# Two trunk layers of a diffusion backbone: root mean squares taken per token, weight splits moved ahead, last norm's order changed

## Chip, cores and metric

The kernel runs on one core of a Trainium2 chip. The metric is the device time of one execution in microseconds (us); the time before is the median of three runs. The engines are TensorE (PE, matrix products; its weight loads are listed as PEld), ScalarE (ACT), VectorE (DVE) and GpSimd (POOL); SyncE (SP) issues most loads.

## What is computed

All tensors are float32. 128 context tokens and 1,024 latent tokens, 1,024 features each, run through two layers with the same weights; each layer is a token mixer and a SwiGLU feed-forward, and a final norm gives the outputs. The norms are what the change touches.

```python
def _rms_norm(x, g):
    y = x * lax.rsqrt(jnp.mean(x * x, axis=-1, keepdims=True) + EPS)
    return y * g
def _modulate(h, shift, scale):
    return h * (1 + scale) + shift
...
for i in range(DEPTH):           # 2 layers
    h = _modulate(_rms_norm(x, norm1_g[i]), sh1, sc1)
    out = _chunk_mlp(h, ...) if i % 2 == 0 else _mla(h, ...)
    x = x + g1 * out
    h = _modulate(_rms_norm(x, norm2_g[i]), sh2, sc2)
    x = x + g2 * _swiglu(h, f_w_in[i], f_w_out[i])
y = _rms_norm(x, final_g)
```

## The kernel before

The residual `x` lies with features on partitions: 8 tiles of 128 x 1,152 (all tokens). Each float32 matrix product is made of three products of rounded parts: an operand `h` is split into `hhi` (rounded copy, made by ACT) and `hlo` (the difference, made by DVE), a weight unit `wraw` of 128 x 1,024 into `whi` and `wlo` in the same way, and PE adds hhi x whi, hlo x whi and hhi x wlo. Products run over three banks of 384 tokens.

Each engine has a program of its own, written out by hand and joined to the others by semaphore counts; there is no planner. Classes in the code: `Products` (PE), `Activations` (ACT, all of whose instructions carry line L963), `Elementwise` (DVE), `Moves` (POOL), `Loads` (SP). An engine that waits holds everything behind it in its own program.

A **boundary** is the stretch where a layer's last output products end and the next part's norm starts. There are three: mixer of layer 0 to its feed-forward (840 to 919 us of the span), feed-forward of layer 0 to attention (1694 to 1777 us), and the end, final norm and stores (from 3517 us; the tail). There the tokens go in three thirds of 384 columns, and a third's tiles in the groups (0, 1, 2), (3, 4, 5), (6, 7). Per third and in this order:

- `last_out_jobs` / `third_tile` (PE, L572): 6 products of 384 columns per tile, 48 a third; `third_out` (DVE, L1530) adds gate times product to `x`.
- `third_squares` (ACT): squares of `x`, the first into `acc`, the others into a ring of three slots; `third_sums` (POOL, L2093): seven additions into `acc`.
- `mean_square` (PE, L562): a product of a matrix of ones with `acc`, which leaves every token's sum on all 128 partitions; `third_root` (ACT): Sqrt of 128 x 384; `third_rstd` (DVE, L1539): its reciprocal, 128 x 384.
- `third_lo` and `third_norm`: DVE takes `tmp` = x * gain * rstd (L1553), ACT `hhi` = round(tmp + shift), DVE `hlo` (L1562).
- `third_in_jobs` (PE, L623): the products of the third with the next part's first two weight units; for each third all of unit 0, then all of unit 1, 24 products each. The split of these two units (ACT `whi`, DVE `wlo`, L1462) stands in both programs among the tiles of the second third.

After it PE goes on with the ordinary jobs (`parts`, L516) over all tokens. In the tail there is no `hhi`: DVE takes `yt` = x * final gain * rstd (`y_tiles`, L1622), PE transposes it (`turn`, L663) into two PSUM banks, ACT and DVE copy these in turn to `yst` (`y_rows`, L1632), and POOL issues the stores (L2183, L2185). The rotary tables `csk` that the attention starts with are loaded by POOL (L2131) into the buffers that the last `hlo` step frees.

The roots elsewhere in the kernel (`statistics`, L686, L677, L1481, L1490) are already taken per token in nine columns and spread by a diagonal.

## Time and profile before

| | before |
|---|---|
| median of 3 runs | 3604.93 us (3590.65 to 3611.07) |
| profiled execution, its own time | 3596.05 us |
| its span | 3594.5 us |
| granted clock of TensorE, mean over the span | 0.953 |
| PE busy | 3291.0 us, 92% |
| DVE busy | 1815.3 us, 51% |
| ACT busy | 930.2 us, 26% |
| POOL busy | 118.7 us, 3% |

"Busy" is time with an instruction at work; the chain of waits is the path that ended last, each piece followed back to what released it; a window lists the busy time of each engine in a stretch, with the clock that TensorE was granted in it (1.00 is full speed). In timelines and groups a row reads: engine, line, operation, output<-inputs, shape, count, and in brackets the idle time before it with its releaser.

### The profile page before, as it was taken

What the parts mean: (1) busy time and instruction counts of PE and PEld (TensorE: products, weight loads), DVE (VectorE), ACT (ScalarE), POOL (GpSimd) and SP (SyncE); (2) the same over time, 40 slices, a digit from 0 to 9 for tenths busy, and PEclk for the clock granted to TensorE, in tenths of its full rate; (3) what the DMA queues carried; (4) which work ended last, traced back from release to release, by engine and by line L of the source; (5) the groups of instructions that cost most, each with busy time, mean ns of one, the idle gap of its engine ahead of it and who ended that gap; (6) DMA issues with size and microseconds to landing.
All of it is one profiled execution on the core that took longest, in us unless ns stands there. A gap on an engine that the chain in (4) does not pass through costs nothing.

```text
span 3594.5 us, 48421 instructions
## 1 busy us (share of the span) xinstructions
PE 3291.0 (92%) x18911; PEld 3196.7 (89%) x18911; DVE 1815.3 (51%) x3047; ACT 930.2 (26%) x1204; POOL 118.7 (3%) x163
## 2 busy tenths in 40 slices
PE   6899999996999999999779788989969999999995
PEld 5898999996999999999779777878769999999995
DVE  5766787877432333323744556555554333333335
ACT  2322111113211111111412445463633111111112
POOL 0000000002000000000200000000000000000002
PEclk6999999998999999999889999999979999999998
DMA  6344433330111111111103101010001111111111
GB/s 201 101 140 122 132 101 101 113 101 25 47 41 41 41 41 47 41 41 38 45 22 121 59 26 39 14 33 26 13 12 36 42 41 41 41 41 41 41 41 53
DMA packets 272680, 210.37 MB, mean 59 GB/s; under 512 B 15102, under 2 KB 243756, under 8 KB 272572
## 3 DMA queue, kind: packets, MB, share of 16 engines
q1 hardware_dynamic: 260908, 163.50, 15.3%
q0 software_dynamic: 11664, 45.39, 3.6%
q8 instruction: 72, 1.18, 0.1%
q14 instruction: 36, 0.29, 0.0%
HBM read 185.10 MB, written 23.76 MB: 58 GB/s over the span
## 4 chain that ended last, share of the span: by engine, by line
PE 81%; DVE 9%; ACT 5%; issue 3%; DMA 1%; POOL 0%; SPq 0%; ACTq 0%; DVEq 0%; POOLq 0%
PE set L516 67%; PE set L900 4%; PE set L888 3%; PE turned L663 2%; ACT tmp L963 2%; DVE soft L2051 1%; PE set L572 1%; ACT pr L963 1%; DVE ptl L2067 1%; PE set L623 1%; DVE x L1530 1%; PE set L550 1%; PE set L714 1%; ACT pth L963 1%; DVE tmp L1553 1%
## 5 line engine op out<-in xcount | busy, mean ns | idle before, releaser
L516 PE MATMUL set<-hhi,whi 128*128 128x384 f32 x2904 | 676.7, 341 | 20.8 <-DVE hlo L1517 11.3
L516 PE MATMUL set<-hhi,wlo 128*128 128x384 f32 x2904 | 670.5, 339 | 0.0
L516 PE MATMUL set<-hlo,whi 128*128 128x384 f32 x2904 | 670.3, 339 | 0.0
L1721 DVE SCALAR_TENSOR_TENSOR x<-set,mod,x 128x128 f32<-128x128 f32 x744 | 413.4, 612 | 307.9 <-PE set L516 307.9
L516 PEld LDWEIGHTS set<-hhi,whi 128*128 128x128 f32 x2904 | 525.7, 190 | 25.3 <-issue 12.6
L516 PEld LDWEIGHTS set<-hlo,whi 128*128 128x128 f32 x2904 | 526.4, 190 | 0.0
L516 PEld LDWEIGHTS set<-hhi,wlo 128*128 128x128 f32 x2904 | 525.8, 190 | 0.0
L1462 DVE TENSOR_TENSOR wlo<-wraw,whi 128x1024 fp32r<-128x1024 f32 x211 | 257.3, 1221 | 480.3 <-ACT whi L963 451.1
L963 ACT ACTIVATE whi<-wraw 128x1024 fp32r<-128x1024 f32 x211 | 221.4, 1051 | 735.6 <-PE set L516 708.5
L963 ACT ACTIVATE tmp<-set 128x1152 f32<-128x1152 f32 x97 | 109.9, 1133 | 851.0 <-PE set L516 842.2
L516 PE MATMUL set<-ghi,whi 128*128 128x384 f32 x1296 | 297.1, 337 | 6.6 <-ACT tmp L963 6.2
L516 PE MATMUL set<-ghi,wlo 128*128 128x384 f32 x1296 | 296.2, 336 | 0.0
L516 PE MATMUL set<-glo,whi 128*128 128x384 f32 x1296 | 296.2, 336 | 0.0
L1820 DVE TENSOR_TENSOR tmp<-set,tmp 128x1152 f32<-128x1152 f32 x42 | 57.0, 1358 | 385.7 <-PE set L516 384.7
L516 PEld LDWEIGHTS set<-ghi,whi 128*128 128x128 f32 x1296 | 231.5, 188 | 7.5 <-ACT tmp L963 6.8
L516 PEld LDWEIGHTS set<-glo,whi 128*128 128x128 f32 x1296 | 232.0, 188 | 0.0
L516 PEld LDWEIGHTS set<-ghi,wlo 128*128 128x128 f32 x1296 | 232.0, 188 | 0.0
L963 ACT ACTIVATE ghi<-tmp 128x1152 fp32r<-128x1152 f32 (+1 forms) x64 | 70.7, 1108 | 585.9 <-DVE tmp L1820 506.5
L1703 DVE SCALAR_TENSOR_TENSOR pa<-adu,cond,pa 128x256 f32<-128x256 f32 x336 | 135.1, 482 | 0.0
L963 ACT ACTIVATE pth<-turned 128x512 fp32r<-128x512 f32 (+2 forms) x200 | 96.6, 513 | 139.1 <-PE turned L663 137.8
L2093 POOL TENSOR_TENSOR acc<-acc,tmp 128x384 f32<-128x384 f32 x63 | 65.9, 1048 | 1964.0 <-ACT tmp L963 1957.1
L900 PE MATMUL set<-pth,vh 128*128 128x256 f32 (+1 forms) x328 | 103.2, 315 | 29.4 <-DVE ptl L2067 29.4
(214 smaller groups left out, 4069.7 us busy)
## 6 DMA issues: line engine op xcount, KB each, us to landing
wraw<-in_f_w_in SPq DMA_DIRECT2D x176, 256.0 KB, 3.0
adu<-in_ada_w SPq DMA_DIRECT2D x48, 512.0 KB, 6.4
wraw<-in_f_w_out SPq DMA_DIRECT2D x88, 256.0 KB, 2.8
wraw<-in_a_w_in SPq DMA_DIRECT2D x64, 256.0 KB, 4.6
v_scratch<-vst POOLq DMA_DIRECT2D x16, 576.0 KB, 3.1
vld<-v_scratch POOLq DMA_DIRECT2D x16, 576.0 KB, 4.3
q_scratch<-tmp POOLq DMA_DIRECT2D x16, 576.0 KB, 3.5
aldr<-in_ada_w SPq DMA_DIRECT2D x8, 1024.0 KB, 9.0
```

Of the source, the lines that this page charges most:

```text
L516: last = nc.tensor.matmul(ps[:, b, 0:cols], w, m[:, b * cols:(b + 1) * cols], start=(i == 0 and p == 0), stop=(i == n - 1 and p == 2))
L550: last = nc.tensor.matmul(ps[t][:, b, 0:CH], w, m[:, n, b * CH:(b + 1) * CH], start=(n == 0 and p == 0), stop=(n == DT - 1 and p == 2))
L572: last = nc.tensor.matmul(out, w, m[:, a, third(t)], start=(a == 0 and p == 0), stop=(a == 1 and p == 2))
L663: last = nc.tensor.transpose(k.tps[b][0:src.shape[-1], n * width:n * width + rows], src, k.ident[0:rows, 0:rows])
L888: last = nc.tensor.matmul(ps[:, bank, 0:n], q[:, c], key[:, lo:lo + n], start=p == 0, stop=p == len(passes) - 1)
L900: last = nc.tensor.matmul(ps[:, 2, 256:256 + n], v[:, b, h, :], m, start=(i == 0 and p == 0), stop=(i == len(blocks) - 1 and p == 2))
L963: return self.nc.scalar.activation(out, in_, func, **kw)
L1462: self.nc.vector.tensor_tensor(o, i, h, ALU.subtract).then_inc(k.lo_done, 1)
L1703: r = v.scalar_tensor_tensor(out, w, x, out, ALU.mult, ALU.add)
L1721: last = v.scalar_tensor_tensor(dst, src, k.mod[:, gate + n, c:c + 1], dst, ALU.mult, ALU.add)
L1820: self.free(self.nc.vector.tensor_tensor(k.tmp[:, 1, :].rearrange("p (b c) -> p b c", b=BANKS), ps[:, :, 0:CH], k.tmp[:, 0, :].rearrange(" ...
L2093: g.tensor_tensor(k.acc[:, third(t)], k.acc[:, third(t)], k.tmp[:, 2, third(a % 3)], ALU.add).then_inc(k.sq3_used, 1)
```

## The change

All three boundaries are rewritten.

- **Early splits.** The two weight units that `third_in_jobs` uses are split while the second third's outputs come in, between their groups, into two buffers of their own (`early`). PE works through them interleaved: unit 1 follows unit 0 by two feature tiles within a third.
- **Roots per token.** `token_sums` (PE) multiplies 128-token blocks of `acc` with one column of ones: three columns, one value a token. ACT takes Sqrt of 128 x 3, and DVE in `diagonal` the reciprocal of 128 x 3 and the product of the identity with it, 128 x 384; `spread` (PE) multiplies ones with these diagonals, and ACT copies the result to `rstd`. These replace the product of ones with `acc`, the root and the reciprocal of 128 x 384.
- **Tables and slots.** A root of a spare 64-byte tile `pre` ahead of the first squares loads the Sqrt table there; the ring of squares has six slots.
- **Last third.** POOL multiplies x by rstd (eight operations, three slots), ACT scales by the gain and adds the shift, ACT rounds to `hhi`, and DVE subtracts. Before, DVE did the first step and the last.
- **Tail.** ACT multiplies `x` by the final gain next to each square; PE transposes before the root is there (third 0 between the last third's first and second group of output products); the root's reciprocal is applied per token, in three columns, at the copies out of PSUM. The last third's squares are summed by DVE (`y_sums`), not by POOL.
- In the feed-forward of layer 0 and in the attention, ACT's first split after the boundary now stands ahead of its first read of a product.

```diff
+    def token_sums(self, t, summed=None):
...
+        for j in range(3):
+            last = nc.tensor.matmul(k.tps[b][:, j:j + 1], k.acc[:, (3 * t + j) * P:(3 * t + j + 1) * P],
+                                    k.ones[:, 0:1], start=True, stop=True)
...
+    def spread(self, t):
+
+        k, nc, b = self.k, self.nc, self.T.odd()
+        self.eng.wait_ge(k.t_free[b], self.T.half())
+        self.eng.wait_ge(k.dg3_ready, 3 * self.N + t + 1)
+        for j in range(3):
+            last = nc.tensor.matmul(k.tps[b][:, j * P:(j + 1) * P], k.ones[:],
+                                    k.acc[:, (3 * t + j) * P:(3 * t + j + 1) * P], start=True, stop=True)
...
-                if t and g == 1:
-                    self.mean_square(t - 1)
+                if to_y and t == 2 and g == 0:
+                    self.y_turns(0, 0)
+                    self.y_turns(0, 1)
+                if not to_y and t == 2 and g == 0:
+                    self.spread(0)
+            if t == 1:
+                self.token_sums(0)
...
+            for n in range(DT + 2):
+                for u in range(2):
+                    m = n - 2 * u
+                    if not 0 <= m < DT:
+                        continue
...
+                    wh, wl = (k.early[u][:, p, m * P:(m + 1) * P] for p in range(2))
...
+                if t == 0 and n == 2:
+                    self.token_sums(1)
+                if t == 0 and n == 5:
+                    self.spread(1)
+                if t == 1 and n == 3:
+                    self.spread(2)
             if t == 0:
-                self.mean_square(2)
+                self.token_sums(2)
...
-    def third_root(self, t):
+    def token_root(self, t):
 
         k, b = self.k, self.T.odd()
         self.eng.wait_ge(k.t_done, self.T.at(1))
-        self.act(k.rstd[:, third(t)], k.tps[b][:, 0:CH], ACT.Sqrt, scale=1.0 / D, bias=k.eps[:, 0:1]
+        self.act(k.rv[:, 3 * t:3 * t + 3], k.tps[b][:, 0:3], ACT.Sqrt, scale=1.0 / D, bias=k.eps[:, 0:1]
...
+    def spread(self, t):
+
+        k, b = self.k, self.T.odd()
+        self.eng.wait_ge(k.t_done, self.T.at(1))
+        self.act(k.rstd[:, third(t)], k.tps[b][:, 0:CH]).then_inc(k.rc3_ready, 1)
+        self.eng.wait_ge(k.rc3_ready, 3 * self.N + t + 1)
+        self.act(k.pre[:], k.eps[:], ACT.Sqrt).then_inc(k.t_free[b], 1)
...
+    def last_third_norm(self, shift):
+
+        k, a = self.k, self.eng
+        for n in range(DT + 1):
+            if n < DT:
+                a.wait_ge(k.xr_ready, 8 * self.N + n + 1)
+                if n >= 3:
+                    a.wait_ge(k.lo3_ready, 24 * self.N + 16 + n - 2)
+                self.act(k.tmp[:, 0, third(n % 3)], k.tmp[:, 3, third(n % 3)], ACT.Identity,
+                         scale=k.gain[:, n, 1:2], bias=k.mod[:, shift + n, 1:2]).then_inc(k.m3_ready, 1)
+            if n > 0:
+                a.wait_ge(k.m3_ready, 8 * self.N + n)
+                self.act(k.hhi[:, n - 1, third(2)], k.tmp[:, 0, third((n - 1) % 3)]).then_inc(k.hi3_ready, 1)
...
     def boundary(self, shift, doubled):
 
+        self.act(self.k.pre[:], self.k.eps[:], ACT.Sqrt)
         for trio in TRIOS:
             self.third_squares(0, trio)
+        self.third_squares(1, TRIOS[0])
+        self.early_split(0, doubled)
+        self.third_squares(1, TRIOS[1])
+        self.early_split(1)
+        self.third_squares(1, TRIOS[2])
+        self.token_root(0)
+        self.third_squares(2, TRIOS[0])
+        self.spread(0)
+        self.third_norm(0, shift, 0, 2)
+        self.third_squares(2, TRIOS[1])
+        self.third_norm(0, shift, 2, 4)
+        self.third_squares(2, TRIOS[2])
+        self.third_norm(0, shift, 4, 5)
+        self.token_root(1)
+        self.third_norm(0, shift, 5, DT)
+        self.spread(1)
+        self.third_norm(1, shift, 0, 4)
+        self.token_root(2)
+        self.third_norm(1, shift, 4, DT)
+        self.spread(2)
+        self.last_third_norm(shift)
...
+    def y_squares(self, t, trio):
...
+            self.act(dst, k.x[:, n, third(t)], ACT.Square).then_inc(k.sq3_ready, 1)
+            if t == 2 and n == 0:
+                self.eng.wait_ge(k.t_done, self.y_turned)
+            self.act(k.yt[:, t % 2, n, :], k.x[:, n, third(t)], scale=k.vecs[:, V_FG + n:V_FG + n + 1]
+                     ).then_inc(k.g3_ready, 1)
...
+    def last_boundary(self):
+
+        k = self.k
+        self.act(k.pre[:], k.eps[:], ACT.Sqrt)
+        self.y_turned = self.T.at(1 + 6)
+        for trio in TRIOS:
+            self.y_squares(0, trio)
+        for trio in TRIOS:
+            self.y_squares(1, trio)
+        self.token_root(0)
+        self.y_rows(0, 0)
+        self.y_rows(0, 1)
+        for trio in TRIOS:
+            self.y_squares(2, trio)
...
-    def third_rstd(self, t):
-
-        k, b = self.k, self.T.odd()
+    def diagonal(self, t):
...
-        self.nc.vector.reciprocal(k.rstd[:, third(t)], k.rstd[:, third(t)]).then_inc(k.rc3_ready, 1)
+        self.T.step(2)
+        r = k.rv[:, 3 * t:3 * t + 3]
+        v.reciprocal(r, r).then_inc(k.rv3_ready, 1)
+        self.eng.wait_ge(k.rv3_ready, 3 * self.N + t + 1)
+        v.tensor_tensor(k.acc[:, third(t)].rearrange("p (b c) -> p b c", c=P),
+                        k.ident[:].unsqueeze(1).to_broadcast([P, 3, P]),
+                        r.unsqueeze(2).to_broadcast([P, 3, P]), ALU.mult).then_inc(k.dg3_ready, 1)
...
+    def last_third_lo(self):
+
+        k = self.k
+        for n in range(DT):
+            self.eng.wait_ge(k.hi3_ready, 24 * self.N + 16 + n + 1)
+            self.nc.vector.tensor_tensor(k.hlo[:, n, third(2)], k.tmp[:, 0, third(n % 3)],
+                                         k.hhi[:, n, third(2)], ALU.subtract).then_inc(k.lo3_ready, 1)
...
         for trio in TRIOS:
             self.third_out(gate, 0, trio)
         self.third_out(gate, 1, TRIOS[0])
+        self.early_split(0, doubled)
         self.third_out(gate, 1, TRIOS[1])
-        self.third_rstd(0)
+        self.early_split(1)
         self.third_out(gate, 1, TRIOS[2])
-        shift += layer * ADA
+        self.third_out(gate, 2, TRIOS[0])
+        self.diagonal(0)
         self.third_lo(0, shift, 0, 3)
-        self.third_out(gate, 2, TRIOS[0])
-        self.third_lo(0, shift, 3, 6)
         self.third_out(gate, 2, TRIOS[1])
-        self.third_lo(0, shift, 6, DT + 2)
-        self.third_rstd(1)
+        self.third_lo(0, shift, 3, 5)
         self.third_out(gate, 2, TRIOS[2])
-        self.third_lo(1, shift, 0, 3)
-        self.split(double=doubled)
-        self.third_lo(1, shift, 3, 6)
-        self.split()
+        self.third_lo(0, shift, 5, 7)
+        self.diagonal(1)
+        self.third_lo(0, shift, 7, DT + 2)
+        self.third_lo(1, shift, 0, 6)
+        self.diagonal(2)
         self.third_lo(1, shift, 6, DT + 2)
-        self.third_rstd(2)
-        self.third_lo(2, shift, 0, DT + 2)
+        self.last_third_lo()
...
+    def y_sums(self):
+
+        k = self.k
+        acc = k.acc[:, third(2)]
+        for n in range(1, DT):
+            self.eng.wait_ge(k.sq3_ready, 24 * self.N + 16 + n + 1)
+            if n > 1:
+                self.eng.wait_ge(k.sqv_used, n - 1)
+            self.nc.vector.tensor_tensor(acc, acc, square_slot(k, 14 + n - 1), ALU.add).then_inc(k.sqv_used, 1)
...
+    def last_boundary(self, gate):
+
+        for t in range(2):
+            for trio in TRIOS:
+                self.third_out(gate, t, trio)
+        self.third_out(gate, 2, TRIOS[0])
+        self.y_rstd(0)
+        self.y_rows(0)
+        self.third_out(gate, 2, TRIOS[1])
+        self.third_out(gate, 2, TRIOS[2])
+        self.y_sums()
+        for t in (1, 2):
+            self.y_rstd(t)
+            self.y_rows(t)
...
+        g.wait_ge(k.rc3_ready, 3 * self.N + 3)
+        for n in range(DT):
+            if n >= 3:
+                g.wait_ge(k.m3_ready, 8 * self.N + n - 2)
+            g.tensor_tensor(k.tmp[:, 3, third(n % 3)], k.x[:, n, third(2)], k.rstd[:, third(2)], ALU.mult
+                            ).then_inc(k.xr_ready, 1)
...
```

Places in the programs, as instructions of one engine in program order. VectorE at the first boundary, from the outputs (`x`) of thirds 0 and 1 (first row) on; before:

```order
L1530 SCALAR_TENSOR_TENSOR x<-set,mod,x 128x384 x6
L1539 RECIPROCAL rstd<-rstd 128x384
L1530 SCALAR_TENSOR_TENSOR x<-set,mod,x 128x384 x2
L1553 SCALAR_TENSOR_TENSOR tmp<-x,gain,rstd 128x128
L1553 SCALAR_TENSOR_TENSOR tmp<-x,gain,rstd 128x256
L1553 SCALAR_TENSOR_TENSOR tmp<-x,gain,rstd 128x128
L1553 SCALAR_TENSOR_TENSOR tmp<-x,gain,rstd 128x256
L1553 SCALAR_TENSOR_TENSOR tmp<-x,gain,rstd 128x128
```

and now (`early_82`, `early_83` hold the splits of the two units):

```order
L1679 SCALAR_TENSOR_TENSOR x<-set,mod,x 128x384 x3
L1611 TENSOR_TENSOR early_82<-wraw,early_82 128x1024
L1679 SCALAR_TENSOR_TENSOR x<-set,mod,x 128x384 x3
L1611 TENSOR_TENSOR early_83<-wraw,early_83 128x1024
L1679 SCALAR_TENSOR_TENSOR x<-set,mod,x 128x384 x5
L1689 RECIPROCAL rv<-rv 128x3
L1691 TENSOR_TENSOR acc<-ident,rv 128x384
L1707 SCALAR_TENSOR_TENSOR tmp<-x,gain,rstd 128x128
L1707 SCALAR_TENSOR_TENSOR tmp<-x,gain,rstd 128x256
L1707 SCALAR_TENSOR_TENSOR tmp<-x,gain,rstd 128x128
```

The splits stand between the groups of outputs of the second third, three more outputs come ahead of the root's place, and in that place stand two short steps for a reciprocal of 128 x 384.

GpSimd, first boundary and on to the load for the attention; before:

```order
L120 COMPARE_AND_BRANCH
L2093 ISA
L2093 TENSOR_TENSOR acc<-acc,tmp 128x384 x42
L2131 DMA csk<-in_rope 128x2x1152
L2132 DMA cin<-in_cache_ckv 128x2x256
```

and now:

```order
L125 COMPARE_AND_BRANCH
L2262 ISA
L2262 TENSOR_TENSOR acc<-acc,tmp 128x384 x21
L2274 TENSOR_TENSOR tmp<-x,rstd 128x384 x8
L2262 TENSOR_TENSOR acc<-acc,tmp 128x384 x21
L2274 TENSOR_TENSOR tmp<-x,rstd 128x384 x8
L2307 DMA csk<-in_rope 128x2x1152
```

Each boundary's additions are now followed by eight multiplications for its last third, which stand ahead of the next boundary's additions and, at the second, of the load of `csk`.

VectorE in the tail, to its end; before:

```order
L1530 SCALAR_TENSOR_TENSOR x<-set,mod,x 128x384 x6
L1539 RECIPROCAL rstd<-rstd 128x384
L1530 SCALAR_TENSOR_TENSOR x<-set,mod,x 128x384 x2
L1622 SCALAR_TENSOR_TENSOR yt<-x,vecs,rstd 128x384 x8
L1530 SCALAR_TENSOR_TENSOR x<-set,mod,x 128x384 x6
L1539 RECIPROCAL rstd<-rstd 128x384
L1530 SCALAR_TENSOR_TENSOR x<-set,mod,x 128x384 x2
L1622 SCALAR_TENSOR_TENSOR yt<-x,vecs,rstd 128x384 x8
L1632 COPY yst<-turned 128x512 x2
L1539 RECIPROCAL rstd<-rstd 128x384
L1622 SCALAR_TENSOR_TENSOR yt<-x,vecs,rstd 128x384 x8
L1632 COPY yst<-turned 128x512 x4
```

and now:

```order
L1679 SCALAR_TENSOR_TENSOR x<-set,mod,x 128x384 x11
L1775 RECIPROCAL rv<-rv 128x3
L1785 TENSOR_SCALAR yst<-turned,rv 128x512 x3
L1679 SCALAR_TENSOR_TENSOR x<-set,mod,x 128x384 x5
L1767 TENSOR_TENSOR acc<-acc,tmp 128x384 x7
L1775 RECIPROCAL rv<-rv 128x3
L1785 TENSOR_SCALAR yst<-turned,rv 128x512 x3
L1775 RECIPROCAL rv<-rv 128x3
L1785 TENSOR_SCALAR yst<-turned,rv 128x512 x3
```

The 24 multiplications by the gain are gone from here, the seven additions of the last third have come, and the copies out of PSUM carry the product with the reciprocal.

## Rows read from the trace of the kernel before

**Rows 1.** Windows of core 0: length, busy by engine, TensorE clock, DMA share, GB/s.
```profile
874.00:891.00 17.00, 0.00 (x0) 0.00 (x0) 13.34 (x27) 9.11 (x19) 6.01 (x6) 0.59 0.00 0
891.00:894.00 3.00, 2.93 (x9) 2.96 (x10) 2.96 (x4) 1.46 (x3) 1.82 (x2) 0.50 0.58 170
...
935.00:1120.00 185.00, 185.00 (x1069) 185.00 (x1068) 62.47 (x85) 26.05 (x25) 0.00 (x0) 1.00 0.14 43
```

**Rows 2.** Chain of waits, first boundary: start us, length us, engine and line.
```profile
858.97 1.35 ACT tmp L963 x3
...
860.34 1.28 ACT L963
861.63 0.59 ACT rstd L963
...
889.59 1.23 DVE wlo L1462
...
902.69 2.56 DVE rstd L1539
...
919.46 10.57 PE set L516 x61
```

**Rows 3.** Timeline of VectorE, first boundary: start, length, instruction, idle before.
```profile
854.12 1.67 DVE L1530 SCALAR_TENSOR_TENSOR x<-set,mod,x 128x384 f32<-128x384 f32 x3 [1.75 <-PE set L572]
...
878.29 2.06 DVE L1562 SCALAR_TENSOR_TENSOR hlo<-tmp,mod,hhi 128x128 fp32r<-128x128 f32 x6
...
892.02 1.36 DVE L1562 SCALAR_TENSOR_TENSOR hlo<-tmp,mod,hhi 128x384 fp32r<-128x384 f32 x1
...
912.79 1.67 DVE L1562 SCALAR_TENSOR_TENSOR hlo<-tmp,mod,hhi 128x384 fp32r<-128x384 f32 x3
```

**Rows 4.** Timeline of GpSimd, first boundary.
```profile
850.82 12.41 POOL L2093 TENSOR_TENSOR acc<-acc,tmp 128x384 f32<-128x384 f32 x11 [0.15 <-POOL acc L2093]
...
890.05 2.91 POOL L2093 TENSOR_TENSOR acc<-acc,tmp 128x384 f32<-128x384 f32 x2 [4.30 <-ACT tmp L963]
```

**Rows 5.** Groups by line and shape, VectorE: busy us, mean ns, idle before.
```profile
L1539 DVE RECIPROCAL rstd<-rstd 128x384 f32<-128x384 f32 x9 | 23.0, 2553 | 27.1 <-ACT rstd L963 27.1
...
L1490 DVE TENSOR_TENSOR acc<-ident,rv 128x1152 f32<-128x1152 f32 x4 | 5.4, 1359 | 1.1 <-ACT rv L963 1.1
...
L1481 DVE RECIPROCAL rv<-rv 128x9 f32<-128x9 f32 x5 | 1.1, 215 | 0.2
```

**Rows 6.** Timeline of TensorE in the attention part, a spread by diagonals.
```profile
2682.02 4.18 PE L677 MATMUL set<-acc,ones 128*128 128x128 f32 x18 [2.31 <-DVE acc L1490]
```

**Rows 7.** Timeline of ScalarE, end of the first boundary.
```profile
915.34 1.13 ACT L963 ACTIVATE tmp<-set 128x1152 f32<-128x1152 f32 x1 [0.51 <-PE set L623]
916.37 1.05 ACT L963 ACTIVATE whi<-wraw 128x1024 fp32r<-128x1024 f32 x1
```

**Rows 8.** Chain of waits, second boundary.
```profile
1769.88 5.63 DMA csk<-in_rope
...
1776.97 14.37 PE set L516 x72
```

**Rows 9.** Chain of waits, tail.
```profile
3522.10 8.66 PE set L572 x48
...
3539.29 5.73 DVE yt L1622 x8
...
3568.46 4.32 DVE yt L1622 x8
3573.53 3.80 PE turned L663 x16
```

**Rows 10.** Timeline of ScalarE, tail.
```profile
3539.32 0.94 ACT L963 ACTIVATE tmp<-x 128x384 f32<-128x384 f32 x2 [3.58 <-DVE x L1530]
...
3580.65 0.60 ACT L963 ACTIVATE yst<-turned 128x512 f32<-128x512 f32 x1 [0.75 <-PE turned L663]
```

**Rows 11.** Timeline of TensorE, tail: a burst that waited for VectorE.
```profile
3539.34 0.57 PE L572 MATMUL set<-ghi,whi 128*128 128x384 f32 x1 [2.01 <-DVE x L1530]
```

More of the change, by code:

```diff
@@ L109, in third, with square_slot @@
     return slice(t * CH, (t + 1) * CH)
+def square_slot(k, a):
+    return k.tmp[:, 2 + a // 3 % 2, third(a % 3)]
 def third_parts(t):
@@ L190, in __init__ @@
         self.adu, = region(late + 2 * UNIT * 4 + 2 * TOK * 4, ("adu", [P, 2, UNIT], F32))
+        self.early = region(late + 2 * UNIT * 4 + 2 * TOK * 4, ("early0", [P, 2, UNIT], F32R))
+        self.early += region(late, ("early1", [P, 2, UNIT], F32R))
+        self.pre = place("pre", [P, 1], F32, pre_at)
         keys = [P, CT, KEYS]
@@ new lines, in boundary @@
+        self.spread(1)
[4 more added lines that the diff above has]
+        self.last_third_norm(shift)
+        self.N += 1
+    def y_squares(self, t, trio):
+        k, J = self.k, self.J
+        J.step()
+        self.eng.wait_ge(k.freed[J.odd(-1)], J.half(-1) + 1)
+        for n in trio:
+            a = 7 * t + n - 1
+            if n == 0:
+                dst = k.acc[:, third(t)]
+            else:
+                dst = square_slot(k, a)
+                if a < 20:
+                    self.eng.wait_ge(k.sq3_used, 21 * self.N + a - 5)
+                else:
+                    self.eng.wait_ge(k.sqv_used, 1)
+            self.act(dst, k.x[:, n, third(t)], ACT.Square).then_inc(k.sq3_ready, 1)
[3 more added lines that the diff above has]
+                     ).then_inc(k.g3_ready, 1)
@@ L1220, in ffn @@
             self.norm(layer * ADA + SH2)
-        self.gate()
-        self.split()
+            self.gate()
+            self.split()
+        else:
+            self.split()
+            self.gate()
         with repeat(self.eng, FT // 2 - 1, (self.J, 12), (self.U, 6), (self.A, 2)):
@@ L1233, in ffn @@
             return
[L1234 to L1244 removed]
+        self.last_boundary()
     def wide(self, dst):
@@ L2169, in program @@
         T.step(50 * (HEADS // 2))
+        for t in range(2):
+            self.third_sums(t, 1, DT)
         for t in range(3):
-            self.third_sums(t, 1, DT)
-        T.step(2)
-        for t in range(3):
-            if t == 1:
-                T.step()
-            T.step(6)
+            T.step(1 + 6)
             for b in range(3):
```

198 lines of the change are left out of this document (101 added, 97 removed).

## The prediction

> **What bounds the kernel now.** I read the page first: TensorE is busy 92% of the span, so a change on the other engines can only be worth something where TensorE waits. The 40 slices show where: around slice 10, around slice 19, and the last. These are the three boundaries, so I read the windows, the chain of waits and the timelines of each engine there.
>
> In the middle of a normal stretch TensorE has no gap, a granted clock of 1.00, and a product every 185.00/1069 = 0.173 us; in the first boundary it stands still for all of 874 to 891, and the first products after it run at a clock of 0.50, 2.93/9 = 0.33 us each [rows 1]. (1.00 and 0.50 are the levels 2.4 and 1.2 GHz.) The chain of waits says why: squares, a table load, the root, and later the weight split `wlo`, for which the whole of TensorE's program waits [rows 2]. VectorE is nearly full in that time; what it does takes three reciprocals of 2.55 us [rows 5] and, where GpSimd is adding at the same time, steps that last 1.36 us, not 0.6 [rows 3]; GpSimd's own addition then takes 2.91/2 = 1.46 us, not 12.41/11 = 1.13 [rows 4]. These two slow each other down. The tail is a chain through VectorE: gains, reciprocal, gains, turns [rows 9].
>
> **The first boundary, step by step.** Until the first outputs of the second third, 854.12 + 1.67 = 855.8 [rows 3], nothing on VectorE changes. Then it waits for the first early split: three squares 1.35 [rows 2], the rounded copy 1.05 [rows 7], the difference 1.23 [rows 2], and 0.4 for GpSimd at work beside it (half of 1.36 less 0.61): 859.8. Outputs of 1.67: 861.5. The second split, the same 4.0: 865.5. Two outputs 1.04: 866.6; the last third's first group 1.67: 868.2. The diagonal is a reciprocal of 0.2 [rows 5] and a third of a 1.36 us product, with fixed cost 0.55: 869.0. `spread` is three products of two passes each, six by 4.18/18 = 0.23 [rows 6]: 870.4. The copy on ScalarE costs what the root cost, 0.59 [rows 2]: 871.0. Before, the roots were ready at 861.63 + 0.59 and a reciprocal of 2.55, 864.8 [rows 2, 5]. So the norm of the first third starts **6.2 us later**.
>
> That third's norm ends at 878.29 + 2.06 = 880.35 [rows 3], 15.55 after its roots, with eight outputs of 4.5 us within; its own work is 11.1. Now five outputs (2.8) and the next diagonal (0.8) lie within, and GpSimd adds beside it without a stop, which I price at five additions by 0.55: 2.7. Together 17.4: it ends at 888.4. `spread` for the second third stands on TensorE behind the products of the first six tiles, whose `hlo` is done at 887.1: six products 1.05, `spread` 1.4, copy 0.6 make 890.2. The second third costs what the last one cost before, from the end of its reciprocal, 902.69 + 2.56 = 905.25, to 912.79 + 1.67 = 914.46 [rows 2, 3], that is 9.2, and the diagonal of 0.8: 900.2; the roots of the last third are there at 899.7.
>
> The last third is now a chain through GpSimd: eight multiplications, for which no row stands, between 1.13 and 1.46 us each by its additions [rows 4]; I take 1.3, since VectorE works beside most of them: 10.4, to 910.1. The last tile then needs two ScalarE steps of 0.6 and a difference of 0.61: **911.9, against 914.46**. So of the saved reciprocals and splits only 2.6 us are left at this point.
>
> What resumes is different too. Before, TensorE still had unit 1 of the last third to do after the last `hlo` and came to the ordinary jobs at 919.46 [rows 2]. With the interleaving only 12 products (2.1 us) are left, but these jobs now wait for ScalarE: last `hhi` at 911.3, 0.9 if products of this stretch run at the low clock, the split 1.05 [rows 7], a table load of 1.28 [rows 2], and the read of the product set 1.13 [rows 7], which frees the set: 915.7. **Gain 3.7 us.** Bounds: if GpSimd's steps take 1.46 throughout and VectorE loses as much again, the end comes 5 later, a loss of 1.4; without any mutual slowing 2.7, 1.4 and what the spreads lose are returned, a gain of 9.4.
>
> The table load is one place where a page speaks. In the rows the load lasts 1.28 us, and the root starts 0.01 after its end [rows 2]. The Trainium skill, "ScalarE: Activation LUTs", section "What ACT_TABLE_LOAD costs", gives about 1.28 us and a drain of about 1.38 us, 2.66 us a switch; by that the resume would come 1.4 later and the gain here would be 2.3. The trace shows no drain, and I go by the trace.
>
> **The second boundary.** The same work, but what resumes last is another thing: the attention's jobs wait for the load of `csk`, issued when the last `hlo` frees its buffer, 5.63 us long, and the jobs start at 1776.97, 7.1 us after that load began [rows 8]. It begins as late as before behind the last `hlo`, whichever engine computed it, so of the two gains only the earlier `hlo` counts, 2.6 less the low-clock 0.9: **about 2 us** (bounds: 3 lost by the same slowing, 7.7 gained without it).
>
> **The tail.** The products of the first outputs, 3522.10 + 8.66 = 3530.8, stay [rows 9]. ScalarE now does a square and a gain per tile, 0.47 each [rows 10], and ends the second third at 3537.3; root and reciprocal 0.2 each. VectorE has no reciprocal and no gain, so the burst that began at 3539.34 after 2.01 us of waiting [rows 11] no longer waits; TensorE does 18 products (3536.8) and six turns of third 0, whose copies free two banks in turn, 1.8 us a pair: 3542.9. The last 30 products at 0.175: 3548.2. VectorE's outputs, ScalarE's last two squares and gains, and the last additions on VectorE (0.61 each, behind the squares) end at 3553.2; then turns and copies of the second third 5.7, the sums 1.4 (as a spread), root and reciprocal with handovers 0.6, and the last six turns 4.2, less what overlaps: about 3564.5 for the last copy, against 3580.65 + 0.60 = 3581.25 [rows 10]. Removed from the chain are the gains, 5.73 and 4.32 us and one more like the first [rows 9], and most of three reciprocals; what eats it is the additions, the turns ahead of the last products and the wait of the second third's root behind all of ScalarE's squares. **16 us earlier** (12 if products run at the low clock, 19 if turns hide). Stores and the end follow the last copy as before.
>
> The early load of the root's table and the split moved ahead of the gate cost nothing where ScalarE waits for outputs; if that wait were gone, 1.28 and 1.05 us a boundary would return. Six ring slots let ScalarE run ahead and cost nothing.
>
> **Sum.** 3.7 + 2 + 16 = 22 us off the profiled execution: 3596.05 - 22 = 3574. The four times known of the kernel before average 3600.7, 4.65 above that execution, so 3578.
>
> **Rivals.**
>
> A: the mutual slowing costs nothing, since GpSimd's operands lie elsewhere or the steps miss each other. For it: the steps beside the 12.41 us of additions were not all slow; against: [rows 3, 4]. Then 9.4 + 7.7 + 17 = 34: 3567.
>
> B: TensorE's work now comes in small bursts, tile by tile. If it gets the low level through each boundary, the 144 products of a boundary take 0.33 us, the spreads wait behind them, and both boundaries give back what they gained; the tail gives 14. 3587. For it: 0.59 over the idle stretch and 0.50 behind it [rows 1]; against: the gaps become short. The Trainium skill, "TensorE: Matmul & The Clock Gate", section "HAM oscillation — how this bites in real kernels", describes bursts of products between waits that stay at the low clock; by it the time would be the one of this case.
>
> C, slower: the low level holds in all three stretches, and TensorE becomes the bound. Products could begin at 874; 48 a third by 0.33 and the sums between them give 926 for the ordinary jobs, with the first of these slow as well 927.5, so 8 us lost at each boundary. In the tail 30 products lose 4.7 and the turns 5 of the 16. Net 16 - 6 = 10 lost: 3611. It decides once TensorE's 16 us a third exceed the other engines' 11 or so; against it is that the products after 891 soon ran at full speed.
>
> D: the change does not do what it says. The order of the instructions shows the splits and the table load moved; it would fail only if the early weights arrived late, and the chain before names no load ahead of these splits [rows 2]. No chance of its own.
>
> **Chances.** Forecast 0.60, A 0.15, B 0.18, C 0.07. A measurement of this kernel tells about 0.5%, 18 us, from no change. Faster by more: 0.55 of the forecast's 0.60, all of A, 0.03 of B: 0.73. Within: 0.05, B's other 0.15, and 0.03 of C: 0.23. Slower: 0.04 of C, where the tail gains nothing. The range leaves out C and the ends of A and B: gains of 39 to 7 us, 3561 to 3594; the forecast's own range is 3570 to 3586.
>
> **What would show it.** In the new profile: roots of the first third ready some 6 us later than before, the norm of the last third 2 to 3 us earlier, ordinary jobs at about 916 and 1775, no reciprocal of 2.55 us, TensorE fed between 874 and 891, the last copy 21 to 22 us earlier. I am wrong if steps of VectorE beside GpSimd take 0.6 (A), if products between 874 and 912 take 0.33 (B, C), or if the tail's gain is under 12.

## The result, and the profile after

The changed kernel takes **3561.84 us**, the median of eight executions (3559.54 to 3567.78). The kernel before, in eight executions beside them, takes 3589.83 us (3574.26 to 3611.07). The ratio is 0.9916, 95% interval 0.9888 to 0.9943: some 20 to 40 us less. The profiled execution took 3561.70 us with a span of 3560.2.

The two profiled executions differ by 34.35 us, and one can say where. Each boundary is counted here from its first output product to the first ordinary product behind it, the tail from its first output product to the end, the feed-forward of layer 1 by the piece that its 4,464 products make in the chain of waits (the 1.7 us between it and the tail are counted with the attention):

| us | before | after | forecast gain | gain in this pair |
|---|---|---|---|---|
| up to the first boundary | 840.1 | 835.9 | 0 | 4.3 |
| first boundary | 79.2 | 79.5 | 3.7 | -0.3 |
| feed-forward of layer 0 | 775.6 | 775.6 | 0 | 0 |
| second boundary | 82.1 | 79.5 | 2 | 2.6 |
| attention | 947.0 | 952.2 | 0 | -5.2 |
| feed-forward of layer 1 | 790.4 | 774.0 | 0 | 16.4 |
| tail | 80.1 | 63.5 | 16 | 16.6 |

The tail did what was forecast, the boundaries nearly nothing, and half of the gain lies in a stretch that the change does not touch. Nor does the change touch the stretch of the attention that lost: from its first product of scores to its last weighted sum, with the columns of [rows 1], before and after:

```profile
2011.50:2633.70 622.20, 555.10 (x3389) 492.54 (x3388) 353.63 (x643) 331.77 (x535) 12.92 (x24) 0.95 0.08 23
```
```profile
2003.80:2632.80 629.00, 563.12 (x3389) 499.71 (x3388) 353.81 (x643) 331.95 (x535) 12.98 (x25) 0.94 0.07 23
```

The products are the same, and the clock is a little lower. In all the traces of this document this stretch takes 616 to 630 us, by and large the shorter the higher its clock (0.97 to 0.94); two single executions can differ by 14 us there.

Now the first boundary. The chain of waits of the changed kernel there; it answers to [rows 2]:

```profile
868.30 5.20 PE set L612 x18
...
889.33 0.50 ACT rstd L1018
...
899.11 2.34 POOL tmp L2274 x2
...
906.42 9.12 PE set L672 x42
915.53 9.53 PE set L533 x55
```

The ordinary jobs start at 915.53; all times here are 2.8 us earlier than on the axis of before, since the first outputs came at 843.70 and not 846.47. In the windows, with the columns of [rows 1]:

```profile
871.00:888.00 17.00, 13.61 (x56) 12.29 (x55) 14.96 (x32) 7.07 (x19) 5.54 (x5) 0.75 0.00 0
888.00:891.00 3.00, 3.00 (x21) 3.00 (x20) 1.70 (x5) 1.19 (x3) 0.00 (x0) 1.00 0.00 0
```

TensorE, idle for 17 us before, is now fed (13.61 of 17), in bursts and at a clock of 0.75. And the timeline of VectorE, which answers to [rows 3]:

```profile
855.37 1.46 DVE L1611 TENSOR_TENSOR early<-wraw,early 128x1024 fp32r<-128x1024 f32 x1 [2.38 <-ACT early L1018]
...
868.86 2.06 DVE L1707 SCALAR_TENSOR_TENSOR tmp<-x,gain,rstd 128x128 f32<-128x128 f32 x6 [2.33 <-ACT rstd L1018]
...
873.52 1.67 DVE L1679 SCALAR_TENSOR_TENSOR x<-set,mod,x 128x384 f32<-128x384 f32 x3 [1.94 <-PE set L612]
...
875.77 1.49 DVE L1716 SCALAR_TENSOR_TENSOR hlo<-tmp,mod,hhi 128x128 fp32r<-128x128 f32 x2
...
886.50 2.06 DVE L1716 SCALAR_TENSOR_TENSOR hlo<-tmp,mod,hhi 128x128 fp32r<-128x128 f32 x6
...
910.17 1.03 DVE L1726 TENSOR_TENSOR hlo<-tmp,hhi 128x384 fp32r<-128x384 f32 x2 [0.73 <-ACT hhi L1018]
```

The norm of the first third starts at 868.86 (forecast 871.0 - 2.8 = 868.2) and ends at 888.56 (forecast 885.6). Five pairs of half steps in it last 1.4 to 1.5 us, where 0.74 is normal, and at 873.52 VectorE has waited 1.94 us for outputs: their 18 products stand on TensorE behind the first spread and took 5.20 us, 0.29 each. GpSimd's additions beside the five pairs and its multiplications, against [rows 4], and ScalarE behind them, against [rows 7]:

```profile
875.83 3.68 POOL L2262 TENSOR_TENSOR acc<-acc,tmp 128x384 f32<-128x384 f32 x3 [7.31 <-ACT tmp L1018]
881.75 2.29 POOL L2262 TENSOR_TENSOR acc<-acc,tmp 128x384 f32<-128x384 f32 x2 [2.23 <-ACT tmp L1018]
899.11 9.40 POOL L2274 TENSOR_TENSOR tmp<-x,rstd 128x384 f32<-128x384 f32 x8 [15.07 <-ACT rstd L1018]
```
```profile
911.52 1.28 ACT L1018 ACT_TABLE_LOAD   x1
914.01 1.14 ACT L1018 ACTIVATE tmp<-set 128x1152 f32<-128x1152 f32 x1 [1.20 <-PE set L672]
```

A multiplication takes 9.40/8 = 1.18 us. The Silu table is loaded at 911.52 and costs nothing: ScalarE then waits 1.20 us for TensorE. The last `hlo` is there at 910.17 + 1.03 = 911.20.

At the second boundary the load of `csk` stands last, as in [rows 8]:

```profile
1763.40 5.61 DMA csk<-in_rope
...
1770.46 14.26 PE set L533 x72
```

The tail's chain and its last copy answer to [rows 9, 10]; no reciprocal of 2.55 us and no gain of VectorE is left in it:

```profile
3504.40 10.70 PE set L612 x60
3515.66 3.25 PE set L612 x18
3524.12 5.22 PE set L612 x30
3535.81 3.93 PE turned L718 x16
```
```profile
3546.47 0.69 ACT L1018 ACTIVATE yst<-turned,rv 128x512 f32<-128x512 f32 x1 [0.75 <-PE turned L718]
```

The last copy ends at 3547.16. The forecast, 3564.5 after first outputs whose 48 products began at 3522.10 [rows 9], is 3546.8 on this axis, where they began at 3504.40. The steps ahead of it fit as well: the first 18 products of the last third end at 3518.91 (forecast 3519.1 on this axis), the turns at 3524.12 (3525.2), the last 30 products at 3529.34 (3530.5).

### The profile page after: what moved, and what is told of

Its sections match the earlier page's. It is cut to its first block, busy times and chain, and to the rows that moved or that the text cites. A ratio compares the mean times of both kernels' runs of the same rounds, so it can differ in the third digit from the quotient of the medians.

```text
span 3560.2 us, 48620 instructions
## 1 busy us (share of the span) xinstructions
PE 3291.7 (92%) x18983; PEld 3197.4 (90%) x18983; DVE 1791.7 (50%) x3023; ACT 949.7 (27%) x1256; POOL 132.5 (4%) x172
## 4 chain that ended last, share of the span: by engine, by line
PE 83%; DVE 8%; ACT 5%; issue 3%; DMA 1%; POOL 0%; SPq 0%; ACTq 0%; DVEq 0%; POOLq 0%
PE set L533 67%; PE set L955 4%; PE set L943 3%; PE turned L718 2%; ACT tmp L1018 2%; PE set L612 2%; DVE soft L2220 1%; ACT pr L1018 1%; PE set L928 1%; DVE ptl L2236 1%; PE set L916 1%; PE set L567 1%; PE set L769 1%; DVE x L1679 1%; ACT pth L1018 1%
```

## Experiments

The runs below were timed in four later sessions. The kernel before took 3598.89, 3593.39, 3599.57 and 3593.87 us beside them, and 3589.83 beside the changed kernel, which was timed only then; a difference of a few us to the changed kernel's 3561.84 is therefore not shown by the times alone.

### Is the second feed-forward slow by chance or by program?

The chain of waits of the kernel before has one piece for each feed-forward, 4,464 products each; the first, and the second:

```profile
919.46 773.78 PE set L516 x4464
```
```profile
2722.35 790.40 PE set L516 x4464
```

The changed kernel has 773.78 and 774.05. I ran the kernel before once more, unchanged.

> The kernel before, unchanged, once more. In its first profiled execution the 4,464 products of the second feed-forward took 790.4 us, in the first feed-forward 773.8, with a granted clock of 1.00 in both. Theory 1 (the 16.4 us belong to that execution, not to the program): the second feed-forward takes another time now, between 774 and 790, while both boundaries (79.4 us from the last split to the ordinary jobs at the second) and the tail (81.8 us after the last ordinary product) take what they took, within 1 us. Rival (the program before is slower there, by where its tiles lie): 790 again in the second, 774 in the first.

Measured: 3599.23 us (ten executions, 3578.95 to 3614.2), and in its trace

```profile
927.92 773.78 PE set L516 x4464
```
```profile
2723.91 788.89 PE set L516 x4464
```

788.89 again: not the chance of one execution, so Theory 1 falls. The starts of the products stand 173.3 ns apart on the mean in the first feed-forward and 176.7 in the second, from beginning to end, at a granted clock of 1.00 in both. In the traces of before, the shorter runs of products in the mixer and the attention have now one of these paces, now the other, and at times a third between them, 174.7; in those of the changed kernel and three variants of it every long stretch had 173.3.

The change has one edit that touches every product: the tile `pre` pushes `hhi`, `hlo`, `ghi`, `glo` 64 bytes on. I made that edit alone in the kernel before,

```diff
-        rest = top[0] + 63 & ~63
+        rest = (top[0] + 63 & ~63) + 64
```

> The kernel before with one edit: every tile behind the small ones (hhi, hlo, ghi, glo and all that share their place) lies 64 bytes further, as in the changed kernel; no instruction is added or moved. In the trace of before long runs of products go at one of two paces, 173.3 or 176.7 ns each, at a granted clock of 1.00; the changed kernel and its variants show 173.3 only. Theory 2 (the place of the tiles decides whether the slower pace can occur): only 173.3 here, times close together, and the whole near 3583, that is 3599 less 16. Rival (the instructions around it decide: the early splits, the order of ScalarE's split and gate): 176.7 in the second feed-forward again, near 3599, spread over 30 us.

and took it back in the changed kernel:

```diff
-        pre_at = top[0] + 63 & ~63
-        rest = pre_at + 64
+        pre_at = top[0] + 28
+        rest = top[0] + 63 & ~63
...
-        self.pre = place("pre", [P, 1], F32, pre_at)
+        self.pre = nc.alloc_sbuf_tensor_at("pre", [P, 1], F32, offset=pre_at)
```

> The changed kernel with one edit: the spare tile lies in the gap behind the last small tile, so that hhi, hlo, ghi, glo lie where they lay before; no instruction is added or moved. Theory 2: the pace of 176.7 ns comes back in some stretches, times spread over 20 to 30 us, and the median rises by some 10 to 17 us, to 3572 to 3579. Rival: 3562 and 173.3 ns as before.

Measured: the kernel before with the shift 3581.33 us (ten, 3575.14 to 3584.16), the changed kernel without it 3584.17 us (ten, 3571.7 to 3593.31). The kernel before took 3593.39 beside them; the ratios are 0.997 (0.995 to 0.999) and 0.9968 (0.9945 to 0.999). Windows of 600 us in both feed-forwards, first of the shifted kernel before, then of the changed kernel unshifted:

```profile
1000.00:1600.00 600.00, 600.00 (x3463) 600.00 (x3462) 205.40 (x272) 84.20 (x80) 0.00 (x0) 1.00 0.14 42
2800.00:3400.00 600.00, 600.00 (x3463) 600.00 (x3463) 205.38 (x272) 84.19 (x80) 0.00 (x0) 1.00 0.14 42
```
```profile
1000.00:1600.00 600.00, 600.00 (x3399) 600.00 (x3398) 204.01 (x271) 83.51 (x80) 0.00 (x0) 1.00 0.14 41
2800.00:3400.00 600.00, 600.00 (x3464) 600.00 (x3463) 206.32 (x275) 84.06 (x80) 0.00 (x0) 1.00 0.14 42
```

3463 products in 600 us are 173.3 ns each; 3399 are 176.5. Without the shift the slow pace is back, in the first feed-forward this time, and the changed kernel is 22 us slower, more than was expected (19.5 us between the two traces: 14.9 in the first feed-forward, 6.5 ahead of the first boundary). With it the kernel before gains 12 us here. **So the place of these tiles, not the moved work, gave the 16 us of the second feed-forward.** Three more runs asked what about the place.

```diff
-        rest = top[0] + 63 & ~63
+        rest = (top[0] + 63 & ~63) + 128
```

> The kernel before with hhi, hlo, ghi, glo and their neighbours moved by 128 bytes, not 64. Before, these tiles begin at 64 beyond a multiple of 128 bytes; moved by 64 they begin at a multiple of 128, and the pace of 176.7 ns was gone. Theory 2a (what counts is a start at a multiple of 128): moved by 128 they are off it again, the 176.7 ns come back in some stretches, times spread over 20 to 30 us with a median of 3590 to 3600. Theory 2b (only that one place was bad, by its distance from the weights): 173.3 ns throughout, near 3581.

```diff
-        top = [16640]
+        top = [16704]
```

> The kernel before with every tile moved by 64 bytes, the weights' parts whi and wlo among them, so that all distances between tiles stay. Theory 2c (the distance between the moving parts and the weights, or other tiles, makes the slower pace): 176.7 ns comes back in some stretches, 3590 to 3600 with a spread of 20 to 30 us. Theory 2d (the place itself of hhi, hlo, ghi, glo, 109,760 and on, makes it): 173.3 ns throughout, 3572 to 3583.

```diff
-        self.hhi, self.hlo, self.ghi, self.glo = region(
-            rest, ("hhi", wide, F32R), ("hlo", wide, F32R),
-            ("ghi", [P, 2, TOK], F32R), ("glo", [P, 2, TOK], F32R))
-        mid = rest + 2 * DT * TOK * 4
+        mid = rest + 2 * DT * TOK * 4 + 64
+        self.hhi, self.hlo = region(rest, ("hhi", wide, F32R), ("hlo", wide, F32R))
+        self.ghi, self.glo = region(mid, ("ghi", [P, 2, TOK], F32R), ("glo", [P, 2, TOK], F32R))
```

> The kernel before with hhi and hlo where they lay and 64 bytes of gap behind them, so that ghi, glo and what shares their place lie 64 bytes further. If the place of hhi and hlo makes the slower pace, it comes back in some stretches (3590 to 3600, spread over 20 to 30 us); if the place of ghi and glo, or of what follows them, makes it, 173.3 ns throughout and 3572 to 3583.

Measured: 128 bytes 3575.86 us (3569.87 to 3577.27; ratio 0.9928, 0.9901 to 0.9955), both feed-forwards at 173.3, so Theory 2a falls:

```profile
2800.00:3400.00 600.00, 600.00 (x3464) 600.00 (x3463) 205.40 (x272) 84.69 (x81) 0.00 (x0) 1.00 0.14 42
```

All tiles together by 64: 3593.94 us (3581.75 to 3609.16; ratio 1.0002, 0.9976 to 1.0028), as before. Its second feed-forward goes at the pace in between, 174.7 ns on the mean:

```profile
2727.37 779.96 PE set L516 x4464
```
```profile
2800.00:3400.00 600.00, 600.00 (x3437) 600.00 (x3436) 205.31 (x272) 84.16 (x80) 0.00 (x0) 1.00 0.14 42
```

`ghi` and what follows alone: 3587.22 us (3581.2 to 3592.95; ratio 0.9959, 0.9932 to 0.9985), between the two. So neither a multiple of 128 bytes nor the place of the moving parts alone decides. What fits all five placements is the distance of the moving parts from tiles ahead of them, which grows by 64 or 128 bytes in the edits that removed the slower paces and stays when all tiles move.

The trace of the third run says more. The mixer has seven runs of some 144 products on `ghi` and `glo` (x144 in the chain) and 31 runs of 50 to 72 products on `hhi` and `hlo`. Where only `ghi` and what follows had moved, all seven runs on `ghi`, `glo` go at 173.3 to 173.7 ns, but 19 of the 31 on `hhi`, `hlo` at 174.7 or 176.7:

```profile
418.66 25.26 PE set L515 x144
447.43 12.85 PE set L515 x72
...
665.10 25.23 PE set L515 x144
```

In the four traces with every tile at the old distance 12 of 28 runs on `ghi`, `glo` are slower, as this one in the kernel before, again:

```profile
419.16 25.70 PE set L516 x144
```

In the eleven traces with all of these tiles moved no run of either kind goes at 174.7 or 176.7. This points to the distance of each product's own moving part; seven runs are few. From which tile the distance counts (the weights are among those ahead), and why a run takes one pace or another, stays open.

### The tail alone

The changed kernel with the tail of before (`mean_square`, `third_root`, `third_rstd`, `y_tiles` and the old `y_rows`, `third_squares` and seven POOL additions for all three thirds):

```diff
-        self.last_boundary()
+        for trio in TRIOS:
+            self.third_squares(0, trio)
+        for t in (1, 2):
+            self.third_squares(t, TRIOS[0])
+            self.third_squares(t, TRIOS[1])
+            self.third_root(t - 1)
...
```

> The changed kernel with the tail of the kernel before (sums by a product of ones over 384 columns, three roots and reciprocals of 128x384, gains on VectorE, turns behind the reciprocal); both inner boundaries stay as changed. Theory 1: the tail takes 81.8 us again, not 65.2, so the whole is 16.6 over the changed kernel, about 3578; the boundaries stay at the changed kernel's times. Rival (most of the gain of 28 us lies in the boundaries and what follows them): under 10 over the changed kernel.

Measured: 3579.28 us (seven, 3574.8 to 3580.73), 17.4 over the changed kernel; its tail takes 79.4 us against 63.5. The tail is worth what it was forecast to be.

### What holds the boundaries

GpSimd's additions cut to 8 columns:

```diff
-            g.tensor_tensor(k.acc[:, third(t)], k.acc[:, third(t)], square_slot(k, a), ALU.add
+            g.tensor_tensor(k.acc[:, t * CH:t * CH + 8], k.acc[:, t * CH:t * CH + 8], square_slot(k, a)[:, 0:8], ALU.add
```

> The changed kernel with GpSimd's additions of squares cut to 8 columns of each 384 (all but 24 of the 1,152 tokens get a wrong root), so GpSimd hardly works while VectorE norms the first third. Theory (VectorE's steps last 1.36 to 1.5 us beside GpSimd, 0.6 to 0.74 alone): no step of 1.4 us left in the first third, which then takes 16 us after its roots, not 19.7, and the ordinary jobs start 2 to 3 us sooner at each boundary. Rival (these steps are slow because ScalarE reads the same tiles): the 1.4 us steps stay.

Measured, one execution: 3554.28 us. VectorE's timeline in the first third:

```profile
871.99 2.06 DVE L1707 SCALAR_TENSOR_TENSOR tmp<-x,gain,rstd 128x128 f32<-128x128 f32 x6 [2.33 <-ACT rstd L1018]
...
878.79 0.75 DVE L1716 SCALAR_TENSOR_TENSOR hlo<-tmp,mod,hhi 128x128 fp32r<-128x128 f32 x2
879.58 0.75 DVE L1707 SCALAR_TENSOR_TENSOR tmp<-x,gain,rstd 128x128 f32<-128x128 f32 x2
880.33 0.75 DVE L1716 SCALAR_TENSOR_TENSOR hlo<-tmp,mod,hhi 128x128 fp32r<-128x128 f32 x2
...
886.21 2.06 DVE L1716 SCALAR_TENSOR_TENSOR hlo<-tmp,mod,hhi 128x128 fp32r<-128x128 f32 x6
```

No 1.4 us step is left, and the third takes 886.21 + 2.06 - 871.99 = 16.3 us, not 888.56 - 868.86 = 19.7. The boundaries take 73.8 and 76.1 us, not 79.5 and 79.5; counted from VectorE's first output, so without the first 27 products, which the trace of the changed kernel has 1.5 us slower at a lower clock, 67.4 and 70.4, not 71.7 and 73.8. The two engines do slow each other; the Trainium skill, "SBUF — State Buffer", section "Who interferes with whom", has the rule: a VectorE step that reads two tiles from SBUF contends with GpSimd's reads. The trace agrees: the steps of 1.4 us read two SBUF tiles and ran while GpSimd read.

The last third back on VectorE:

```diff
-        self.last_third_norm(shift)
+        self.third_norm(2, shift, 0, DT)
...
-        self.last_third_lo()
+        self.third_lo(2, shift, 0, DT + 2)
```

> The changed kernel, but the last third of both inner boundaries is normed as before: VectorE multiplies by gain and root, ScalarE rounds, VectorE subtracts; GpSimd's eight multiplications are gone. Theory: the chain GpSimd-ScalarE-ScalarE-VectorE is the longer one: from the copied roots to the last hlo 12.1 us with it, 9.2 without, so each boundary ends 2 to 3 us sooner and the whole takes 3556 to 3558. Rival (TensorE is the bound of the last third, since it has 42 products left when the fourth hlo of it arrives): no change, 3562 within 1.

Measured: 3556.93 us (four, 3553.78 to 3558.79), 4.9 less; boundaries of 74.7 and 77.5 us. The edit of the last third was a loss: the chain over three engines is longer than the two steps that it took from VectorE.

The order of the two units:

```diff
-            for n in range(DT + 2):
-                for u in range(2):
-                    m = n - 2 * u
-                    if not 0 <= m < DT:
-                        continue
+            for n in range(2 * DT):
+                for u, m in (divmod(n, DT),):
```

> The changed kernel, but within each third TensorE does all of weight unit 0 and then all of unit 1, as before, where the change lets unit 1 follow by two tiles. My step in the prediction: interleaving leaves 12 products behind the last hlo where 24 to 33 were left, 2 us or more a boundary; so 4 us over the changed kernel, 3566, and the ordinary jobs start 2 us later at the first boundary. Rival (TensorE has 42 products left when the third hlo of the last third arrives, and works without a gap from there, so that the order does not matter): 3562 within 2.

Measured: 3566.5 us (four, 3555.36 to 3568.13), boundaries of 82.3 and 81.0 us, 2.8 and 1.5 longer. The median fits my step, the spread is too wide to be sure; from VectorE's first output the first boundary takes 74.5 us, where three traces with the interleaving have 70.2 to 71.7, the second 75.4, where they have 73.8 to 75.6.

Both early splits late:

```diff
         self.third_squares(1, TRIOS[0])
-        self.early_split(0, doubled)
         self.third_squares(1, TRIOS[1])
-        self.early_split(1)
         self.third_squares(1, TRIOS[2])
...
         self.third_squares(2, TRIOS[2])
+        self.early_split(0, doubled)
+        self.early_split(1)
```

> The changed kernel with both early splits behind the last outputs of the last third, on ScalarE and VectorE; PE starts the products of the first third only then. Theory: the early place costs VectorE two waits of 2.4 us, so the norm of the first third starts some 5 us sooner without them, but the products start later and TensorE has more left at the end: 1 to 3 us worse at each boundary, 3564 to 3568. Rival (the early splits only cost): 2 to 4 us better, 3555 to 3559.

Measured: 3563.11 us (four, 3559.53 to 3566.34), 1.3 more than the changed kernel and within its own spread. Neither side: where the splits were put, they gain next to nothing.

Roots of whole rows at the inner boundaries:

```diff
-                    self.token_sums(1)
-                if t == 0 and n == 5:
-                    self.spread(1)
-                if t == 1 and n == 3:
-                    self.spread(2)
+                    self.mean_square(1)
...
-        self.diagonal(0)
+        self.third_rstd(0)
```

> The changed kernel with the roots of the two inner boundaries taken as before (product of ones with the sums, root and reciprocal of 128x384, no diagonals); the tail keeps the roots per token. Theory: a diagonal and a spread cost 0.8 on VectorE, 1.6 on TensorE and 0.5 on ScalarE, and the spreads of the second and third third wait behind products, so that against a reciprocal of 2.55 us little is won: 3560 to 3565. Rival (VectorE is what the boundary runs at, and three reciprocals take 5.3 us more of it): 4 to 5 us later at each boundary, 3570 to 3572.

Measured: 3560.36 us (four, 3558.88 to 3562.68): the same. At the inner boundaries the diagonals win nothing over reciprocals of 2.55 us.

### A faster version

Two more edits lie in what the traces show. VectorE's first split of the attention stands behind the wait for `csk`, though it does not need it; and VectorE stands idle 2.4 us ahead of each early split, since ScalarE squares first.

```diff
+        self.split()
         J.step()
         self.eng.wait_ge(k.freed[self.J.odd(-1)], self.J.half(-1) + 1)
         dve.wait_ge(k.rope_loaded, 16)
-        self.split()
```

> The changed kernel with the last third on VectorE again and, at the start of the attention, VectorE's split of the first weight unit put ahead of its wait for the table csk. Theory: at the second boundary the ordinary jobs wait 7.1 us for the load only because the split stands behind the wait; without it they start some 4 us sooner, and the whole is 3552 to 3554. Rival (the rotation that needs the table is needed by TensorE at once): the wait turns up again a few products later, 3557.

```diff
-        self.third_squares(1, TRIOS[0])
         self.early_split(0, doubled)
-        self.third_squares(1, TRIOS[1])
+        self.third_squares(1, TRIOS[0])
         self.early_split(1)
+        self.third_squares(1, TRIOS[1])
```

> As the kernel with the split first, and ScalarE takes each early split ahead of the squares of the group of outputs that it followed. Theory: in the changed kernel VectorE stands idle for 2.4 us ahead of each early split, while ScalarE squares and splits; both waits go, and each boundary ends up to 4 us sooner: 3545 to 3550. Rival (VectorE then waits for outputs of TensorE, which are no faster): the time stays at that of the kernel with the split first, within 1.

Measured: 3547.09 us (four, 3543.63 to 3549.98) with the split first, second boundary 73.0 us, not 77.5. The two profiled executions, 3553.78 and 3549.89, differ by 3.9 us, all of it there; that the rest of the 9.8 us between the medians, of four executions each, is the edit's is not shown. With the splits ahead of the squares as well **3543.9 us** (four, 3534.05 to 3546.59; ratio to the kernel before 0.9864, 0.9826 to 0.9901), boundaries 71.6 and 70.7 us. That is 18 us below the changed kernel. The gain over the split first shows in the boundaries (3.1 and 2.3 us); the times of the two overlap. VectorE there has no idle time ahead of either split:

```profile
856.42 1.79 DVE L1611 TENSOR_TENSOR early<-wraw,early 128x1024 fp32r<-128x1024 f32 x1
...
859.72 1.43 DVE L1611 TENSOR_TENSOR early<-wraw,early 128x1024 fp32r<-128x1024 f32 x1
```

The rival of the first edit, a wait for the rotation that needs the table, has little left: the wait is back in this chain 72 products after the second boundary, but TensorE stands idle for 0.34 us only, ahead of 1772.04:

```profile
1755.41 6.39 DMA csk<-in_rope
...
1770.66 1.24 DVE wlo L1596
...
1772.04 8.06 PE set L533 x45
```

## Why the prediction was wrong, step by step

- **Direction and the tail: right.** "16 us earlier" was 16.6 in the pair of traces and 17.4 by the old tail put back. The last copy was forecast to 0.4 us, the three steps read above to 1.2, so it was not luck.
- **The sum: wrong by a term that it did not have.** The prediction let the early load of the table cost nothing, and never priced the place of the spare tile `pre` that came with it. Moving the tiles by its 64 bytes is worth 12 us in the kernel before and 22 in the changed one. Without it my sum of 22 meets 3581.33 - 3561.84 = 19.5 us, the kernel before with the shift against the changed kernel: right in size. In the traces of these two, where every long stretch has 173.3 ns, the boundaries gain 1.6 and 1.7 us and the tail 16.4.
- **The level: wrong with it.** I added 4.65 us for the four times known. The executions of the kernel before spread over 32 to 37 us in each session, and with the shift they lie within 9, so most of this spread goes with the paces; I had taken it for noise. Of the miss of 16 us, 3578 against 3561.84, some 19 are this level, 3600.7 against 3581.33, less the 2.5 by which the gains fell short of 22. The trace for it was there: the two feed-forwards have the same 4,464 products and took 773.78 and 790.40 us. I never compared them, since TensorE was busy in both and the clock 1.00.
- **The first boundary: 3.7 us forecast, about 1.9 measured.** The -0.3 in the pair of traces holds 1.5 us that the first 27 products lost at a lower clock (0.61, not 0.77), ahead of anything that the change moves. From VectorE's first output, where the forecast's account starts, the pair has 72.8 and 71.7 us, and the mean over all traces with either form goes from 73.0 (six, 72.8 to 73.3) to 71.1 (three, 70.2 to 71.7). The failed terms are these. The slowing beside GpSimd, "five additions by 0.55: 2.7", was 3.5 (five pairs by 0.7), and a wait of 1.9 us for outputs behind the spread was not seen. The resume was mis-described as well: TensorE, not ScalarE's gate, ends last. From 906.42 it has 42 products in one run, 9.12 us, at a clock of 0.57 up to 909 and of 1.00 from 912; 24 of them, not 12, stand behind the last `hlo` at 911.20, and the ordinary jobs start at 918.3 on the forecast's axis, not 915.7.
- **The second boundary: 2 us forecast, 2.6 in the pair, about 1 over all traces.** The wait for `csk` stood last, as said.
- **Rival A** came nearest to the time, 3567, for the wrong reason. Its condition did not hold, and its price of 5.7 us for each boundary was too high: without GpSimd's additions they are 4.3 and 3.4 us shorter from the first output on. **Rivals B and C:** the clock did fall between the bursts (0.75 from 871 to 888), but not to 0.50 throughout. The Trainium skill, "TensorE: Matmul & The Clock Gate", section "HAM oscillation — how this bites in real kernels", told of such bursts; the trace bears it out in part, at 9.12/42 = 0.22 us a product, not 0.33.

## What to carry to other kernels

Two stretches with the same instructions are a free control: compare their times and the spread of the runs before costing a change, and ask of every new tile what it pushes. Moving work to an idle engine gains only if the chain through it is not longer, and if it does not slow the engine that it relieves. Where an engine's program waits, look at what stands behind the wait and does not need it.

## What the runs showed of the hardware

- Products of 128 x 384 in a long run went at 173.3, 174.7 or 176.7 ns each on the mean, with the granted clock at 1.00, and a run of 4,464 kept its pace. Whether the slower paces occur went with the distance of the moving parts from the tiles ahead of them: 64 or 128 bytes more removed them, 64 bytes for all tiles did not. The Trainium skill, "SBUF — State Buffer", section "Who interferes with whom", gives TensorE independent ports for the moving operand and the weights and says that it never waits; the runs here show a difference that this does not explain.
- A pair of VectorE's half steps on two SBUF tiles took 0.74 us alone and 1.4 to 1.5 beside GpSimd's additions; GpSimd's additions, one after another, took 1.13 to 1.46 us each, and its multiplications 1.18.
- ScalarE's table load took 1.28 us and showed no drain behind it, before or after: where the next step waited for nothing, it started 0.01 us after the load.
